# VectorE's order of work in a chunked scan: two units per drain instead of one drain per dependent pair

**Trace summary.** One profiled execution on the slowest core, in us unless ns is written; L12 is line 12 of the kernel. 1 busy time (PEld: TensorE's weight loads), 2 busy tenths in 40 slices (PEclk: granted clock), 3 DMA queues, 4 the chain that ended last, 5 costly groups with the idle time before them and its releaser, 6 DMA issues. The chain is left out here.

```text
span 3297.2 us, 42389 instructions
## 1 busy us (share of the span) xinstructions
PE 3134.9 (95%) x17000; PEld 2051.0 (62%) x17000; DVE 1368.3 (41%) x2165; ACT 979.6 (30%) x2192; POOL 858.9 (26%) x602
## 2 busy tenths in 40 slices
PE   7999999999999999999899799888999999899999
PEld 4778887778733333337687333333777767678887
DVE  4038877884221111115874221111627864443321
ACT  4111225763222121214463201001443342432212
POOL 5333334760001101032401000000432224234443
PEclk9999999999999999999999899999999999999999
DMA  7544455444399999984303999999222323132230
GB/s 262 181 147 141 161 194 173 164 144 154 139 364 404 393 397 395 402 298 154 139 2 135 371 421 421 421 421 385 100 87 86 106 83 142 58 115 102 76 137 37
DMA packets 273040, 701.47 MB, mean 213 GB/s; under 512 B 16112, under 2 KB 63052, under 8 KB 270284
## 3 DMA queue, kind: packets, MB, share of 16 engines
q1 hardware_dynamic: 264588, 676.63, 53.7%
q0 software_dynamic: 6528, 16.78, 2.0%
q10 hardware_dynamic: 1728, 5.33, 0.4%
HBM read 649.39 MB, written 49.32 MB: 212 GB/s over the span
## 5 line engine op out<-in xcount | busy, mean ns | idle before, releaser
L794 PE MATMUL ps<-h_parts,weights_high 128*128 128x512 f32 (+3 forms) x2560 | 737.7, 373 | 2.9 <-PEq L270 2.6
L135 POOL TENSOR_TENSOR weights_low<-ring,weights_high 128x1024 fp32r<-128x1024 f32 (+1 forms) x209 | 510.9, 2448 | 721.3 <-ACT weights_high L128 709.5
L794 PEld LDWEIGHTS ps<-h_parts,weights_high 128*128 128x128 f32 (+2 forms) x2560 | 461.6, 188 | 107.2 <-issue 15.2
L794 PE MATMUL ps<-h_parts,weights_low 128*128 128x512 f32 (+2 forms) x1280 | 476.0, 372 | 0.0
L2517 PE MATMUL ps<-area 128*64 128x512 f32 (+1 forms) x1728 | 298.7, 595 | 0.2
L794 PEld LDWEIGHTS ps<-h_parts,weights_low 128*128 128x128 f32 (+1 forms) x1280 | 240.2, 188 | 45.9
L128 ACT ACTIVATE weights_high<-ring 128x1024 fp32r<-128x1024 f32 x135 | 141.1, 1053 | 253.0 <-PE ps L794 234.0
L2517 PEld LDWEIGHTS ps<-area 128*64 128x64 f32 (+1 forms) x1728 | 88.0, 123 | 195.2 <-issue 195.2
L2732 PE MATMUL ps<-area 128*64 128x512 f32 x832 | 188.9, 607 | 15.3 <-ACT area L2823 7.0
L794 PE MATMUL ps<-weights_high,h_parts 128*128 128x512 f32 x608 | 196.4, 398 | 0.5 <-DVE h_parts L3837 0.5
L1282 DVE SCALAR_TENSOR_TENSOR area<-area,param_columns 128x772 f32<-128x772 f32 x128 | 184.2, 1439 | 9.9 <-issue 0.4
(11 more groups left out here) (542 smaller groups left out, 5016.5 us busy)
## 6 DMA issues: line engine op xcount, KB each, us to landing
area<-in_moe_w SPq DMA_DIRECT2D x106, 2048.0 KB, 23.8
ring<-in_moe_w SPq DMA_DIRECT2D x51, 2048.0 KB, 24.1
weight_parts<-in_moe_w SPq DMA_DIRECT2D x34, 2048.0 KB, 24.2
ring<-in_ada_w SPq DMA_DIRECT2D x24, 2048.0 KB, 8.5
ring<-in_ssd_in_w SPq DMA_DIRECT2D x12, 2048.0 KB, 8.1
ring<-in_w_in SPq DMA_DIRECT2D x11, 2048.0 KB, 7.7
ring<-in_w_ffn_in SPq DMA_DIRECT2D x10, 2048.0 KB, 7.8
area<-x_dram SPq DMA_DIRECT2D x12, 1024.0 KB, 7.5
```

The costliest lines, as they stand in the source:

```text
L135: pool.tensor_tensor(lo, views[k][:, ks, cols], hi, ALU.subtract).then_inc(self.low_p, 1)
L794: mm = pe.matmul(out, a, b, start=start and n == 0, stop=stop and n == 2)
```

**Old kernel.**

| what | before |
|---|---|
| measured time, median of 3 | 3294.72 us |
| profiled execution, span | 3297.2 us |
| PE, DVE, ACT, POOL busy over the span | 95%, 41%, 30%, 26% |
| 670 to 700 us (inside the scan): PE, DVE, ACT, POOL busy of 30 us | 29.57, 27.76, 22.83, 26.71 us |
| granted TensorE clock in that stretch | 1.00 |
| the same four engines, 580 to 610 us | 28.48, 27.64, 21.57, 24.31 us |
| L1585, the sum of the exponentials, mean of 48 (shortest shown 0.68 us) | 830 ns |
| L1602, idle before it for L1430's products, 40 of them | 3.4 us in 6 waits |
| L1422, idle before it for L1604, 160 matmul records | 6.2 us |
| starts of L1422 of two full units in a row, no idle time between | 655.22, 658.97 us |

**Computes.**

```python
acum = jnp.cumsum(a, axis=-1)
seg = jnp.exp(jnp.where(tri, acum[..., :, None] - acum[..., None, :], -jnp.inf))
cb = jnp.einsum('bclgn,bcsgn->bcgls', Cc, Bc)
y_diag = jnp.einsum('bcgrls,bcsgrp->bclgrp', cb[:, :, :, None] * seg, xdt)
states = jnp.einsum('bcsgn,bcgrs,bcsgrp->bcgrpn', Bc, decay_end, xdt)
def step(h, inp):
    dec, st = inp
    return dec[..., None, None] * h + st, h
h_last, h_prev = lax.scan(step, h0, (chunk_decay, states))   # axes moved
y_off = jnp.einsum('bclgn,bcgrpn,bcgrl->bclgrp', Cc, h_prev, jnp.exp(acum))
y = y_diag + y_off
```

**Change tried.** VectorE treats a full unit and the slim unit ahead of it in one turn. First come the sum of the exponentials of the next full unit, the decay of the slim unit's state, the full unit's off-diagonal product and the decay of its state; then one drain; then the addition to the slim unit's state, the weights' product, the sum of y and the addition to the full unit's state. The slim unit's state was updated right behind the full unit before it; it is now updated in the turn of the full unit behind it, after the wait for that unit's y. The other engines' programs are unchanged.

```diff
@@ -1575,44 +1575,81 @@
             dve.drain().then_inc(blocked, 1)
             four = lambda x, e: x.rearrange("p (h e) -> p h e", e=e)
 
-            def weights(u):
-
-                if u >= len(full):
-                    return
-                a, b = ex[:, u % 3, 0, :], ex[:, u % 3, 1, :]
-                dve.wait_ge(cb_s, u + 1)
-                dve.wait_ge(exp_s, 2 * u + 2)
-                dve.tensor_tensor(a, a, b, ALU.add)
-                dve.drain()
-                dve.tensor_tensor(four(a, P), four(a, P), cb_at(u).unsqueeze(1).broadcast_to([P, HPG, P]), ALU.mult).then_inc(mt_s, 1)
-
-            weights(0)
-            for n, (m, d, i, c, g) in enumerate(units):
+            def join(u):
+
+                if u < len(full):
+                    dve.wait_ge(exp_s, 2 * u + 2)
+                    dve.tensor_tensor(ex[:, u % 3, 0, :], ex[:, u % 3, 0, :], ex[:, u % 3, 1, :], ALU.add)
+
+            def weigh(u):
+
+                if u < len(full):
+                    a = ex[:, u % 3, 0, :]
+                    dve.wait_ge(cb_s, u + 1)
+                    dve.tensor_tensor(four(a, P), four(a, P), cb_at(u).unsqueeze(1).broadcast_to([P, HPG, P]), ALU.mult).then_inc(mt_s, 1)
+
+            def heads(x, n):
+                m, d, i, c, g = units[n]
                 hs = d * H + g * HPG
-                heads = lambda x: x[:, c, hs:hs + HPG].unsqueeze(2).broadcast_to([P, HPG, HD])
-                if n in nth:
-                    u = nth[n]
-                    weights(u + 1)
-                    if d == 1 and u >= 2 and units[full[u - 2]][1] == 1:
-                        dve.wait_ge(yadd_s, add_count[full[u - 2]])
-
-                    dst = t.y[:, c, g * W:(g + 1) * W] if d == 0 else y2[:, u % 2, :]
-                    dve.wait_ge(y_s, y_count[n])
-                    if i > 0:
-                        dve.tensor_tensor(four(y1, HD), four(ps[:, 4 + n % 2, 0:W], HD), heads(ea), ALU.mult)
-                        dve.drain()
-                        dve.tensor_tensor(dst, ps[:, 4 + n % 2, W:2 * W], y1, ALU.add).then_inc(full_s, 1)
-                    else:
-                        dve.tensor_copy(dst, ps[:, 4 + n % 2, W:2 * W]).then_inc(full_s, 1)
+                return x[:, c, hs:hs + HPG].unsqueeze(2).broadcast_to([P, HPG, HD])
+
+            def decay(n):
+
+                m, d, i, c, g = units[n]
+                if has_state(n) and i > 0:
+                    sv = state[:, g * W:(g + 1) * W]
+                    dve.tensor_tensor(four(sv, HD), four(sv, HD), heads(dec, n), ALU.mult)
+
+            def renew(n):
+
+                m, d, i, c, g = units[n]
                 if has_state(n):
                     dve.wait_ge(st_s, st_count[n])
                     sv, new = state[:, g * W:(g + 1) * W], state_at(st_count[n])
                     if i > 0:
-                        dve.tensor_tensor(four(sv, HD), four(sv, HD), heads(dec), ALU.mult)
-                        dve.drain()
                         dve.tensor_tensor(sv, new, sv, ALU.add).then_inc(new_s, 1)
                     else:
                         dve.tensor_copy(sv, new).then_inc(new_s, 1)
+
+            def off_part(n):
+
+                if units[n][2] > 0:
+                    dve.tensor_tensor(four(y1, HD), four(ps[:, 4 + n % 2, 0:W], HD), heads(ea, n), ALU.mult)
+
+            def sum_y(n):
+
+                m, d, i, c, g = units[n]
+                u = nth[n]
+                if d == 1 and u >= 2 and units[full[u - 2]][1] == 1:
+                    dve.wait_ge(yadd_s, add_count[full[u - 2]])
+                dst = t.y[:, c, g * W:(g + 1) * W] if d == 0 else y2[:, u % 2, :]
+                if i > 0:
+                    dve.tensor_tensor(dst, ps[:, 4 + n % 2, W:2 * W], y1, ALU.add).then_inc(full_s, 1)
+                else:
+                    dve.tensor_copy(dst, ps[:, 4 + n % 2, W:2 * W]).then_inc(full_s, 1)
+
+            join(0)
+            dve.drain()
+            weigh(0)
+            held = None
+            for n, (m, d, i, c, g) in enumerate(units):
+                if n not in nth:
+                    held = n if has_state(n) else None
+                    continue
+                join(nth[n] + 1)
+                if held is not None:
+                    dve.wait_ge(st_s, st_count[held])
+                    decay(held)
+                dve.wait_ge(y_s, y_count[n])
+                off_part(n)
+                decay(n)
+                dve.drain()
+                if held is not None:
+                    renew(held)
+                    held = None
+                weigh(nth[n] + 1)
+                sum_y(n)
+                renew(n)
```

**Predicted.** VectorE narrowly set the pace before; a new loop through TensorE would then bound middle pairs at 4.3 us. About +2 us there and +3 us in first and last chunks gave 3300 us, 8 in 10 between 3291 and 3308.

**Outcome.** Run time went up by 0.53%.

The changed kernel takes 3312.72 us (median of 4 runs, 3310.74 to 3314.81) against 3295.26 us beside it: ratio 1.0053, 95% interval 1.0041 to 1.0065, or 17.5 us slower.

The account below looks back on a forecast made before the run.

Parts of the forecast that it names:

- no change as the likeliest case: Whole kernel: within 0.2% of the time before, chance 0.47; slower by over 0.2% 0.41, faster 0.12.
- the slim unit's state is put off: Middle pairs: slim state's addition moves behind the wait for y, closing a new loop; VectorE's gain becomes TensorE's wait.
- The loop's own length: Middle pairs: state product to y and back through VectorE's addition, 4.12 us, plus 0.1 for weight loads no longer hidden.
- what GpSimd costs in the new order: Decay in the middle pairs' loop: averages 517 ns instead of 410, adding 0.1 us, so 4.3 us a pair.
- a case of 4.5 us a pair: Middle pairs: loop's decay regularly meets GpSimd's SBUF traffic; kernel 3305 us; no chance of its own given.
- The path: About 32 middle pairs: the new loop sets the pace, TensorE waiting; 0 to 0.1 us longer each, +2 us.
- The base: Pairs before the change: 4.27 us each, from four pairs taking 17.06 us, VectorE setting the pace.
- The first and last chunks: 16 pairs where TensorE set the pace: weights ahead of sum of y, or drain ahead of state copy; 0.2 us each, +3 us.
- the drains' gain: VectorE in each pair: three of four drains go, saving 0.45 us; VectorE alone would need about 3.8 us.

**Why the prediction was wrong.**

The forecast was 3300 us, between 3291 and 3308, with no change as the likeliest case. The measured time is 3312.72 us, above the range.

- **The main cause: the slim unit's state is put off.** The prediction named it. The slim unit's state is added to only behind the wait for the next full unit's y. That closes a loop: from TensorE's state product through its next products to y, then VectorE's off-diagonal product, decay, drain and addition, and back to TensorE's state product. With the slim state's update alone put back in its own place, and the joint turn kept, the kernel took 3293.65 us, 0.9997 of the time before (0.9987 to 1.0008), and TensorE's wait for the addition, 19.1 us in the changed kernel, was gone. In us a pair of the middle chunks, with GpSimd's full work and with most of it left out:

| slim unit's state | GpSimd's full work | GpSimd's work cut |
|---|---|---|
| put off (the changed kernel) | 4.57 | 4.18 |
| in its own place, joint turn kept | 4.15 | 3.80 |
| the kernel before | 4.17 | 3.91 |

  Putting the state off costs 0.42 us a pair with GpSimd's full work and 0.38 without.
- **The loop's own length was right.** Forecast: 4.12 us and 0.1 for a TensorE that has waited. With GpSimd's work cut, so that nothing else disturbed it, the pairs of the changed kernel lay 4.23 us apart.
- **The step that failed: what GpSimd costs in the new order.** The prediction took the old mean of the decays, 517 ns where the shortest take 410, and added 0.1 us for one decay: 4.3 us a pair, 0 to 0.1 more than before. GpSimd's work costs the changed kernel 4.57 - 4.18 = 0.39 us a pair. The decays went to 847 ns, and two of them bear on the loop: the full unit's, which stands in it, and the slim unit's, ahead of the wait, which held VectorE's off-diagonal product up by 0.46 us in a pair that took 4.85 us. The prediction gave a case of 4.5 us a pair for decays that meet GpSimd regularly, as a rival and not as its forecast; it was the one that came.
- **The path was only partly right.** The prediction let the loop set the pace of all middle pairs. From 652 to 722 us of the changed kernel, 15 pairs, TensorE waited 11.9 us for the addition but VectorE never waited for TensorE: VectorE's own turn, stretched behind GpSimd, set the pace there, and TensorE's products were not what came last. The runs do not separate how much of the 0.42 us the loop costs by itself under GpSimd's full work.
- **The base was also high.** The 4.27 us a pair of before came from four pairs; over all 32 middle pairs it was 4.17. Middle pairs lost 32 x 0.40 = 12.8 us where 2 us were forecast. Of the 0.40, 0.05 was forecast (4.32 against 4.27), 0.10 is the base, and 0.25 is what the pairs took above the forecast loop.
- **Why the decays grew.** VectorE's instructions that read both inputs from SBUF end 0.28 us (256 columns) or 0.55 us (512) behind the end of GpSimd's instruction under way, while the 256-column ones that read one input from PSUM keep their 0.42 us (0.41 to 0.43 in the changed kernel). The Trainium skill, page "SBUF — State Buffer", section "Who interferes with whom", states that a VectorE instruction with two SBUF inputs contends with a GpSimd instruction that reads SBUF; its section "SBUF: two separate sides" states that the one that starts first gets the shared pair for its whole length. By that, an instruction's cost depends on what GpSimd has begun, and the trace agrees (a 128x256 decay took 0.41 us at its shortest, and 1.26 us behind GpSimd's scaling of x). The change sets the sum of the exponentials and the decay of the slim state right behind each other, shortly after the sum of y has set GpSimd off. With the addition to the state put ahead of that sum of y, so that VectorE's next instruction was issued first, the sum of the exponentials fell from 979 to 778 ns; the time fell by 2.5 us only, to 3310.22 us, while VectorE then waited 15.7 us for TensorE's products instead of 9.5.
- **GpSimd alone does not make the change slow.** It stretches the kernel before as well, by 4.17 - 3.91 = 0.26 us a pair; the 0.39 us of the changed kernel are 0.13 more. With GpSimd's work cut in both kernels, the changed one took 3302.87 us and the one before 3284.45 us. The scan alone was then 15.2 us longer, where it is 19.5 us longer with GpSimd's full work.
- **The first and last chunks: both sizes missed.** Forecast were 0.2 us for each of 16 pairs, 3 us together. First chunks lost 0.12 us a pair (1.0 us), last ones 0.70 (5.6 us). The prediction held that TensorE set the pace there before; yet in the last two pairs of before, which prepare no further unit, TensorE already waited 0.38 and 0.60 us for the sum of y. Its products lay 2.62 us apart there and now lie 3.15 apart, because the release of the y bank comes behind the weights' product. TensorE's timeline in the last chunk of the changed kernel shows it:

```profile
729.92 1.00 PE L1430 MATMUL ps<-area,weight_parts 128*128 128x64 f32 x8
...
733.07 1.00 PE L1430 MATMUL ps<-area,weight_parts 128*128 128x64 f32 x8
...
735.68 0.70 PE L1422 MATMUL ps<-area 128*128 128x256 f32 x2 [1.13 <-DVE area L1627]
736.22 1.00 PE L1430 MATMUL ps<-area,weight_parts 128*128 128x64 f32 x8
```

  The off-diagonal product of 735.68 waited 1.13 us for the sum of y, L1627. With the sum of y ahead of the weights' product these distances were 2.61 and 2.71 us, and the last chunks fell from 3.81 to 3.48 us a pair. With the slim state in its own place they took 3.38, so 0.43 of the 0.70 us came with the deferred state and 0.27 with the joint turn. The 0.43 us, 3.4 us over the eight pairs, lie in the three pairs at the chunks' start whose turns still hold state of the chunk before: 4.41, 3.57 and 4.42 us, against 4.15, 2.03 and 2.83 with the slim state in its own place.
- **Where the drains' gain went.** The prediction counted three of four drains, 0.45 us a pair. With the slim state in place two of four go, and the middle pairs stayed at 4.15 us (4.17 before), because the stretching behind GpSimd (the busy time of the decays and of the sums of the exponentials above their shortest) grew from 14.2 to 22.9 us. With GpSimd's work cut as well they fell to 3.80 us, against 3.91 in the kernel before with the same cut; there TensorE's products lie 3.75 us apart, as close as it packs middle pairs in any run. So a saving was there, and it was hidden twice, behind the put-off state and behind GpSimd.

Left open: whether an order exists that keeps the saving under GpSimd's full work; none was tried beyond those above.

**What to carry to other kernels.**

Before an update is batched with later work, follow what its result releases: an addition moved behind a wait for TensorE's next product made a 4.23 us loop where VectorE's own turn was 3.9 us (both with GpSimd's work cut), and 0.45 us of saved drains could not show. Take the cost of an instruction that shares a port from what will run beside it in the new order, not from its mean in the old one: GpSimd cost 0.39 us a pair here where the old mean gave 0.1. If a group of work is to be joined, keep the part that another engine waits for in its old place, and set the release of a bank ahead of work that is needed later.

**What was not expected of the hardware.**

- Behind GpSimd's instruction a VectorE instruction with both inputs in SBUF takes 0.28 us (128x256) or 0.55 us (128x512) from the release, less than its 0.41 and 0.68 us alone: the difference, 0.13 us, passes while it waits.
- The waiting goes both ways: GpSimd's addition of the two directions takes 0.73 us at 659.32 in the changed kernel, and 0.97 us at 660.21, where VectorE's sum of the exponentials held on until 660.60.
- The order of VectorE's work alone changes such waits. In the same 112 instructions, 64 decays and 48 sums of the exponentials, the busy time above the shortest went from 14.2 us before to 42.3 us after, though GpSimd was busy as long as before: 858.9 and 858.8 us over the span.
